# Two transformer blocks on one core: rest rows of experts in wide blocks, a merge branch split one stage ahead, fewer context columns

### What does this kernel compute?

```python
# first block, DEPTH = 1, so `last` is true and y_c is not used
prj_c = modulate(rmsnorm(ctx, norm1[layer]), sh1c, sc1c) @ w_in[layer]
prj_l = modulate(rmsnorm(x, norm1[layer]), sh1, sc1) @ w_in[layer]
y_c, hf_c, hb_c = ssd_mixer(z_c, xbc_c, dt_c, h_zero, h_zero, ...)
y_l, _, _ = ssd_mixer(z_l, xbc_l, dt_l, hf_c, hb_c, ...)
# in ssd_mixer
xbc = silu(depthwise_conv(xbc, conv_w) + conv_b)
xs, bm, cm = split(xbc, [D_SSD, D_SSD + SSD_GROUPS * SSD_STATE], axis=-1)
# in ssd_scan: cm meets only the outputs y, the carried state has none of it
chunk_states = einsum('bcqgn,bcqgrp->bcgrpn', bm, xd * decay_to_end[..., None])
y_off = einsum('bcqgn,bcgrpn->bcqgrp', cm, h_in) * exp(a_cs)[..., None]
# second block
y_a = s5_branch(...)
y_b = sgu_branch(...)
gates = sigmoid(xn @ w_gate[l] + b_gate[l])
merged = g_a * (y_a @ w_branch_a[l]) + g_b * (y_b @ w_branch_b[l])
h = h + gt1[:, None, :] * (merged @ w_out[l])
# both blocks: each token's row goes through the two experts chosen for it
hid = silu(xblk @ w1[e]) * (xblk @ w3[e])
return hid @ w2[e]
```

### Which lines change?

It has three parts. In both mixtures of experts the rest rows of an expert with more than 64 rows go into a wide block of that expert, and only an expert with at most 64 rows in all has a narrow block; wide blocks behind the last filled one are not gathered. In the first mixer's projection, the four chunks of C channels have two groups of columns instead of three (the chunks behind the step sizes had two before), so that the context's columns of C are no longer multiplied, drained or convolved. In the second mixer, branch b and the first half of its weights are loaded and split during the GLU products of the stage ahead, in memory that is kept for both stages; the merge loads and splits the other five units, and multiplies branch b of its first four steps ahead of branch a.

```diff
@@ -407,11 +407,11 @@
                     for t in range(1, T):
                         link(nc.vector.tensor_tensor(Tc[:, t, :], Tc[:, t - 1, :], ps_c[:, t - 1, :], ALU.add))
                     link(nc.vector.tensor_tensor(cnt[:, :], Tc[:, T - 1, :], ps_c[:, T - 1, :], ALU.add))
-                    nc.vector.tensor_scalar(cntb[:, 0:1], cnt[:, 0:1], float(SB), None, ALU.add)
-                    link(nc.vector.tensor_copy(cntb[:, 1:NE], cnt[:, 1:NE]))
-                    link(nc.vector.tensor_scalar(nbig[:, :], cntb[:, :], 1.0 / P, (P - 1.0 - SB) / P - 0.5 + 0.5 / P, ALU.mult, ALU.add))
+                    link(nc.vector.tensor_scalar(nbig[:, :], cnt[:, :], 1.0 / P, (P - 1.0) / P - 0.5 + 0.5 / P, ALU.mult, ALU.add))
                     link(nc.vector.tensor_scalar(nbig[:, :], nbig[:, :], ROUND, None, ALU.add))
                     link(nc.vector.tensor_scalar(nbig[:, :], nbig[:, :], -ROUND, None, ALU.add))
+                    link(nc.vector.scalar_tensor_tensor(out=nbig[:, :], in0=cnt[:, :], scalar=SB + 0.5, in1=nbig[:, :],
+                                                        op0=ALU.is_gt, op1=ALU.mult))
                     link(nc.vector.tensor_scalar(nbig[:, 0:1], nbig[:, 0:1], 1.0, None, ALU.max))
                     link(nc.vector.tensor_scalar(thr[:, :], nbig[:, :], float(P), None, ALU.mult))
                     link(nc.vector.tensor_tensor(nsml[:, :], cnt[:, :], thr[:, :], ALU.is_gt))
@@ -490,7 +490,9 @@
                     v.wait_ge(s_we, 1)
                     link(nc.vector.tensor_scalar(weight[:, :], ps_e, float(P), iota_p[:, 0:1], ALU.mult, ALU.add))
                     link(nc.vector.tensor_tensor(again[:, 1:NB], weight[:, 1:NB], weight[:, 0:NB - 1], ALU.is_equal))
-                    link(nc.vector.scalar_tensor_tensor(out=again[:, 1:NB], in0=iota_s[:, 1:NB], scalar=npair[:, 0:1],
+                    link(nc.vector.tensor_scalar(filled[:, :], n_sml, n_big, npair[:, 0:1], ALU.add, ALU.subtract))
+                    link(nc.vector.tensor_tensor(filled[:, :], filled[:, :], n_big, ALU.max))
+                    link(nc.vector.scalar_tensor_tensor(out=again[:, 1:NB], in0=iota_s[:, 1:NB], scalar=filled[:, 0:1],
                                                         in1=again[:, 1:NB], op0=ALU.is_ge, op1=ALU.add))
                     link(nc.vector.scalar_tensor_tensor(out=idx_w[:, 1:NB], in0=again[:, 1:NB], scalar=8.0 * NE * P,
                                                         in1=weight[:, 1:NB], op0=ALU.mult, op1=ALU.add))
...
@@ -844,6 +846,8 @@
                     link(nc.vector.scalar_tensor_tensor(out=nbig[:, :], in0=ps_n, scalar=1.0 / P, in1=nb0[:, :], op0=ALU.mult, op1=ALU.add))
                     link(nc.vector.tensor_scalar(nbig[:, :], nbig[:, :], ROUND, None, ALU.add))
                     link(nc.vector.tensor_scalar(nbig[:, :], nbig[:, :], -ROUND, None, ALU.add))
+                    link(nc.vector.scalar_tensor_tensor(out=nbig[:, :], in0=ps_n, scalar=SB + 0.5, in1=nbig[:, :],
+                                                        op0=ALU.is_gt, op1=ALU.mult))
                     link(nc.vector.tensor_scalar(nbig[:, 0:1], nbig[:, 0:1], 1.0, None, ALU.max))
                     link(nc.vector.tensor_scalar(thr[:, :], nbig[:, :], float(P), None, ALU.mult))
                     link(nc.vector.tensor_tensor(nsml[:, :], ps_n, thr[:, :], ALU.is_gt))
...
@@ -1677,8 +1683,11 @@
             return DT0, 2 * H
         return ((n - Z0) * P if n < F0 else DT0 + 2 * H + (n - F0) * P), P
 
+    def parts(n):
+        return 3 if n < NT or n == DT else 2
+
     order = [(0, 0), (1, 0), (0, 1), (0, 2), (1, 1), (1, 2)]
-    order += [(n, g) for n in range(2, NCH) for g in range(3 if n <= DT else 2)]
+    order += [(n, g) for n in range(2, NCH) for g in range(parts(n))]
     at = {ng: i for i, ng in enumerate(order)}
     done = [1 + max(i for (m, _), i in at.items() if m == n) for n in range(NCH)]
     tgroups = ((0, 4), (4, 4), (8, NC))
@@ -2032,13 +2041,14 @@
                         v.wait_ge(s_xc, m)
                     if 9 <= m < 13:
                         v.wait_ge(s_ch, m - 8)
+                    cols = OUTW if m < NT else SEQ
                     for k in range(CW):
                         w = cwb[:, k * NM + m:k * NM + m + 1]
-                        x_k = xpad[:, m % 2, k:k + OUTW]
+                        x_k = xpad[:, m % 2, k:k + cols]
                         if k == 0:
-                            link(nc.vector.tensor_scalar(cacc[:, :], x_k, w, None, ALU.mult))
+                            link(nc.vector.tensor_scalar(cacc[:, 0:cols], x_k, w, None, ALU.mult))
                         else:
-                            ins = nc.vector.scalar_tensor_tensor(out=cacc[:, :], in0=x_k, scalar=w, in1=cacc[:, :],
+                            ins = nc.vector.scalar_tensor_tensor(out=cacc[:, 0:cols], in0=x_k, scalar=w, in1=cacc[:, 0:cols],
                                                                  op0=ALU.mult, op1=ALU.add)
                             if k < CW - 1:
                                 link(ins)
...
@@ -2859,11 +2868,40 @@
 PI_IN = 3.1415925
 
 
-def merge(nc, ya_dram, yb_dram, gates, w_a, w_b, m_dram):
+def branch_ahead(nc, ctx, area, X, yb_dram, w_b):
+
+    flat = area[:, :, :, :].rearrange("p a j s -> p (a j s)")
+    U = M2 * 512
+    w_h, w_l = (flat[:, k * U:(k + 1) * U].rearrange("p (m n) -> p m n", m=M2) for k in range(2))
+    y_h, y_l = (flat[:, k * U:(k + 2) * U].rearrange("p (m s) -> p m s", m=M2) for k in (2, 4))
+    raw = [X[:, 2 * r:2 * r + 2, :].rearrange("p a d -> p (a d)").rearrange("p (m n) -> p m n", m=M2) for r in range(2)]
+    s_raw = [ctx.enter_context(nc.semaphore(f"ah_raw{r}")) for r in range(2)]
+    s_hi, s_lo = (ctx.enter_context(nc.semaphore(f"ah_{k}")) for k in ("hi", "lo"))
+    units = [(w_b.rearrange("(m p) n -> p m n", p=P)[:, :, 0:512], w_h, w_l)]
+    units += [(yb_dram[:, :, t], y_h[:, :, t], y_l[:, :, t]) for t in (slice(0, 512), slice(512, SEQ))]
+
+    def load(sp, u):
+        if u >= 2:
+            sp.wait_ge(s_lo, u - 1)
+        sp.dma_start(raw[u % 2], units[u][0]).then_inc(s_raw[u % 2], 16)
+
+    def high(act, u):
+        act.wait_ge(s_raw[u % 2], 16 * (u // 2 + 1))
+        nc.scalar.activation(units[u][1], raw[u % 2], ACT.Copy).then_inc(s_hi, 1)
+
+    def low(v, u):
+        v.wait_ge(s_hi, u + 1)
+        nc.vector.tensor_tensor(units[u][2], raw[u % 2], units[u][1].bitcast(F32), ALU.subtract).then_inc(s_lo, 1)
+
+    return (w_h, w_l), (y_h, y_l), load, high, low, s_lo
+
+
+def merge(nc, ya_dram, gates, w_a, w_b, m_dram, ahead, X):
 
     with ExitStack() as ctx:
-        wh, wl = (ctx.enter_context(nc.sbuf_tensor(f"mg_w{n}", [P, 2, 2, M2, 512], F32R)) for n in "hl")
-        yh, yl = (ctx.enter_context(nc.sbuf_tensor(f"mg_y{n}", [P, 2, M2, SEQ], F32R)) for n in "hl")
+        wh, wl = (ctx.enter_context(nc.sbuf_tensor(f"mg_w{n}", [P, 3, M2, 512], F32R)) for n in "hl")
+        yh, yl = (ctx.enter_context(nc.sbuf_tensor(f"mg_y{n}", [P, M2, SEQ], F32R)) for n in "hl")
+        s_ah = ahead[5]
         gs = ctx.enter_context(nc.sbuf_tensor("mg_gs", [P, 4, 2, 512], F32))
         acc = ctx.enter_context(nc.psum_tensor("mg_acc", [P, 4, 2, 512], F32))
         s_g = [ctx.enter_context(nc.semaphore(f"mg_g{r}")) for r in range(4)]
@@ -2871,20 +2909,32 @@
         s_mm, s_v, s_m = (ctx.enter_context(nc.semaphore(f"mg_{k}")) for k in ("mm", "v", "m"))
         steps = [(m, h) for m in range(D // P) for h in range(2)]
         w_v = [w.rearrange("(m p) n -> p m n", p=P) for w in (w_a, w_b)]
-        y_v = (ya_dram, yb_dram)
+        raw = [X[:, 2 * r:2 * r + 2, :].rearrange("p a d -> p (a d)") for r in range(3)]
+        assert 2 * D == M2 * 512
+        place = {(0, 0): 0, (1, 0): 1, (1, 1): 2}
+
+        def w_parts(n, k):
+            if (n, k) == (0, 1):
+                return ahead[0]
+            return wh[:, place[n, k], :, :], wl[:, place[n, k], :, :]
+
+        def y_parts(k):
+            return ahead[1] if k else (yh, yl)
 
         def w_unit(n, k):
-            return w_v[k][:, :, n * 512:(n + 1) * 512], wh[:, n, k, :, :], wl[:, n, k, :, :]
-
-        def y_unit(k, h):
+            return (w_v[k][:, :, n * 512:(n + 1) * 512], *w_parts(n, k))
+
+        def y_unit(h):
             tok = slice(h * 512, (h + 1) * 512)
-            return y_v[k][:, :, tok], yh[:, k, :, tok], yl[:, k, :, tok]
-
-
-        units = [w_unit(0, 0), y_unit(0, 0), w_unit(0, 1), y_unit(1, 0), y_unit(0, 1), y_unit(1, 1), w_unit(1, 0), w_unit(1, 1)]
-
-        needed = {(0, 0): 2, (0, 1): 4, (1, 0): 5, (1, 1): 6, (8, 0): 7, (8, 1): 8}
-        split_sync, split_scalar, split_vector, s_lo, _ = split_stream(nc, ctx, "mgs", units, M2 * 512, 3)
+            return ya_dram[:, :, tok], yh[:, :, tok], yl[:, :, tok]
+
+
+        units = [w_unit(0, 0), y_unit(0), y_unit(1), w_unit(1, 0), w_unit(1, 1)]
+
+        needed = {(0, 0): 2, (1, 0): 3, (8, 0): 4, (8, 1): 5}
```

(68 more changed lines are left out.)

### Where does the old version spend its time?

One profiled execution on the slowest core, in us unless ns is written; L12 is line 12 of the kernel. 1 busy time (PEld: TensorE's weight loads), 2 busy tenths in 40 slices (PEclk: granted clock), 3 DMA queues, 4 the chain that ended last, 5 costly groups with the idle time before them and its releaser, 6 DMA issues. The chain is left out here.

```text
span 2962.9 us, 39013 instructions
## 1 busy us (share of the span) xinstructions
PE 2657.0 (90%) x14546; PEld 2003.8 (68%) x14546; DVE 1818.5 (61%) x2245; ACT 1089.2 (37%) x1295; POOL 475.3 (16%) x468
## 2 busy tenths in 40 slices
PE   3999996988798799999997898998879799999998
PEld 2788785766477666667664687887658666666664
DVE  3766365896633676666665755772545766666665
ACT  4323222653312245445444421243222244444443
POOL 0000000000000133223323121121000122322232
PEclk6999998999899899999998999899989899999999
DMA  6652374687733699999996415543661599999996
GB/s 241 247 184 75 109 271 153 218 267 271 280 132 147 263 424 425 422 387 364 426 425 229 107 50 111 96 119 112 234 229 58 235 398 425 422 416 419 417 420 234
DMA packets 277633, 775.07 MB, mean 262 GB/s; under 512 B 39079, under 2 KB 161507, under 8 KB 231704
## 3 DMA queue, kind: packets, MB, share of 16 engines
q1 hardware_dynamic: 219248, 473.87, 44.3%
q0 software_dynamic: 29168, 241.21, 19.8%
q10 hardware_dynamic: 29112, 58.54, 5.4%
HBM read 698.39 MB, written 113.67 MB: 274 GB/s over the span
## 5 line engine op out<-in xcount | busy, mean ns | idle before, releaser
L1396 DVE TENSOR_TENSOR m_ringl<-m_wa,m_ringh 128x2048 fp32r<-128x2048 f32 x214 | 489.2, 2287 | 139.3 <-ACT m_ringh L1340 138.0
L1340 ACT ACTIVATE m_ringh<-m_wa 128x2048 fp32r<-128x2048 f32 x214 | 409.7, 1915 | 286.1 <-PE m_ps_y L1277 185.2
L1259 PE MATMUL m_ps_b<-m_wb,m_xTb 128*64 128x256 f32 x2240 | 253.4, 384 | 11.6 <-DMA m_wb<-in_w_dram 6.7
L1851 PE MATMUL xp_acc<-xp_xh,xp_wh 128*128 128x512 f32 (+3 forms) x600 | 223.4, 372 | 7.1 <-DVE xp_xl L2134 7.1
L1259 PEld LDWEIGHTS m_ps_b<-m_wb,m_xTb 128*64 128x64 f32 x2240 | 158.2, 138 | 103.0 <-issue 14.3
L1852 PE MATMUL xp_acc<-xp_xl,xp_wh 128*128 128x512 f32 (+3 forms) x600 | 221.0, 368 | 0.0
L1853 PE MATMUL xp_acc<-xp_xh,xp_wl 128*128 128x512 f32 (+3 forms) x600 | 220.8, 368 | 0.0
L3033 PE MATMUL xq_acc<-xq_xh,xq_wh 128*128 128x512 f32 x448 | 180.0, 402 | 13.6 <-PEq L3102 6.4
L3035 PE MATMUL xq_acc<-xq_xh,xq_wl 128*128 128x512 f32 x448 | 177.7, 397 | 0.0
L3034 PE MATMUL xq_acc<-xq_xl,xq_wh 128*128 128x512 f32 x448 | 177.5, 396 | 0.0
L1287 PE MATMUL m_ps_b<-m_wb,m_hTb 128*64 128x512 f32 x560 | 140.0, 638 | 24.6 <-DMA m_wb<-in_w_dram 17.5
(11 more groups left out here) (745 smaller groups left out, 5624.6 us busy)
## 6 DMA issues: line engine op xcount, KB each, us to landing
m_wb<-in_w_dram SPq DMA_DIRECT2D x102, 1024.0 KB, 23.7
m_wb<-in_w_eg_dram SPq DMA_DIRECT2D x36, 1024.0 KB, 17.9
m_wb<-in_w_eu_dram SPq DMA_DIRECT2D x36, 1024.0 KB, 24.7
m_wb<-in_w_ed_dram SPq DMA_DIRECT2D x36, 1024.0 KB, 21.8
yrows<-xp_steps SPq DMA_DIRECT2D x48, 512.0 KB, 6.8
mt_ring<-in_w_ada_dram SPq DMA_DIRECT2D x24, 1024.0 KB, 11.1
yrows<-m_yra ACTq DMA_DIRECT2D x35, 512.0 KB, 9.5
xp_mring<-in_w_mod_dram SPq DMA_DIRECT2D x32, 512.0 KB, 6.0
```

The source lines that it names most:

```text
L1259: last = nc.tensor.matmul(ps_b[c * SB:(c + 1) * SB, p // 2, :], xT_b[:, k, h * SB:(h + 1) * SB], w[:, k, c * HF:(c + 1) * HF], start=(h == ...
L1340: nc.scalar.activation(ring_h[:, h, :], w_a[p][:, h * WF:(h + 1) * WF], ACT.Copy).then_inc(s_wh, 1)
L1396: nc.vector.tensor_tensor(ring_l[:, h, :], w_a[p][:, h * WF:(h + 1) * WF], ring_h[:, h, :].bitcast(F32), ALU.subtract).then_inc(s_wl, 1)
L1851: nc.tensor.matmul(o, h, xh[:, j, a:a + w], start=(j == 0), stop=False)
```

### How fast was the old version?

| | value |
|---|---|
| median of 3 runs | 2975.8 us (2973.52 to 2979.39) |
| profiled execution, its own time | 2964.69 us |
| its span in the profile | 2962.9 us |
| PE busy | 2657.0 us (90%) |
| DVE busy | 1818.5 us (61%) |
| ACT busy | 1089.2 us (37%) |
| POOL busy | 475.3 us (16%) |
| HBM read, written | 698.39 MB, 113.67 MB |

### What was expected?

Each place had its own bound: TensorE idle before the merge, TensorE's product pace in the projection, weight loads in the expert loops. 11 + 11 + 9 = 31 us off 2975.8 gave 2945 us, range 2920 to 2968 us.

### Faster or slower?

The kernel now needs 1.2% less time.

The changed kernel takes 2935.0 us (median of 4 runs, 2933.9 to 2935.8) against 2975.4 us before (2973.5 to 2979.4): a ratio of 0.9875 (95% interval 0.9857 to 0.9892), 40.4 us less. The profiled executions differ by less, 2962.9 to 2934.0 us of span, because the profiled one of the kernel before was itself some 11 us shorter than its median.

The account below looks back on a forecast made before the run.

Parts of the forecast that it names:

- 11 us from the merge: Merge in the second mixer: splitting branch b beforehand lets TensorE start earlier, less a longer GLU tail; net gain 11 us.
- 11 us from the context's columns: First projection: 96 products of the context's C columns, at 0.115 us each, leave TensorE's path; gain 11 us.
- 9 us from the experts: Both expert loops: one or two spared gathers over both, and an unfilled last block; gain 9 us.
- price of 5 us: Expert loops: each spared 6.3 MB gather, 14.8 us of DMA, returns only what TensorE's pace allows, estimated 5 us.
- feared extra turn: Expert loops: wide blocks outnumber half of all blocks, adding a 32 us turn per loop; 2977 or 3009 us; slower 0.08.
- 12 us less idle TensorE: Merge start: TensorE starts near 2071 us, its first 48 products covering most of branch a's wait; about 12 us back.
- 2 us of later waits: Merge, after its start: later waits of TensorE shrink too, perhaps 2 us gained.
- 3 us lost in the GLU: GLU ahead of the merge: three more splits on ScalarE and VectorE, behind 1 MB loads, lengthen its tail some 3 us.

### Why was the prediction right, and in which steps it was not?

The prediction said 2945 us (2920 to 2968), as 11 us from the merge, 11 us from the context's columns and 9 us from the experts. The kernel takes 2935.0 us against 2975.4 us: faster as forecast, by 40 us where 31 us were forecast. Of the 9 us between the two, 6 to 7 us belong to the experts.

**Main cause.** The 40 us are the sum of three separate savings: weights of expert blocks that are no longer gathered, columns that are no longer multiplied, and a split that no longer keeps TensorE waiting. With each part undone alone, the changed kernel's 2935.0 us became 2951.3 us (experts), 2945.3 us (context) and 2945.6 us (merge): 16 + 10 + 11 = 37 us. The other 3 us lie inside the scatter of the kernel before, whose medians on three occasions were 2971.7, 2972.9 and 2975.4 us. The three kernels were timed on another occasion than the 2935.0 us; taken by their ratios to the kernel before instead (0.9932, 0.9920 and 0.9916 against 0.9875) the parts are 17, 13 and 12 us, 43 us in all. Each of these ratios has an interval of 7 to 9 us to either side. So the sum holds within the scatter, and the single parts are known less sharply than their digits; the traces bear out where each of them arises.

**The context's columns: right.** The step took 96 products of 256 columns at half the 0.23 us between products of 512 columns, 11 us on TensorE's path. The first pass of the projection takes 388.4 us from its first to its last product instead of 399.5 us, 11.1 us less, and with the columns put back alone it took 399.5 us again.

**The experts: the mechanism right, the number of gathers too small.** The step held that the loops are bound by weight loads and that a spared gather of 6.3 MB returns some 5 us of its 14.8 us of DMA time, with one or two spared and an empty last block besides. The bytes on GpSimd's queue, which gathers these weights, fell by 25.16 MB, four gathers. One of the four was that of an empty last block, and put back it cost nothing (2934.7 us against 2936.8 us for the changed kernel beside it). The other three returned 15.4 us by the two traces, 5.1 us each. The term was 9 where 15 to 16 us were measured. That the price of 5 us came so near is in part luck, since it is no constant: in the changed kernel with every wide block gathering again (2970.8 us), three gathers of filled blocks more in the first loop cost 25.5 us, over 8 us each if the empty block's is counted as nothing, and two in the second loop 8.2 us, 4 us each. The feared extra turn did not come: both traces have 18 and 17 turns.

**Why 5 us and not 14.8 us.** Only what reaches TensorE counts. These are TensorE's waits for weight loads in the first and in the second loop (us in total, times, longest), of the kernel before:

```profile
PE m_ps_b L1287 <- DMA m_wb<-in_w_ed_dram: 7.1, 3, 3.4
PE m_ps_b L1259 <- DMA m_wb<-in_w_eu_dram: 4.9, 2, 4.4
...
PE m_ps_b L1287 <- DMA m_wb<-in_w_dram: 17.5, 8, 3.4
PE m_ps_b L1259 <- DMA m_wb<-in_w_dram: 6.7, 4, 3.3
```

and of the changed one:

```profile
PE m_ps_b L1293 <- DMA m_wb<-in_w_ed_dram: 8.1, 3, 3.4
PE m_ps_b L1265 <- DMA m_wb<-in_w_eu_dram: 0.6, 1, 0.6
...
PE m_ps_b L1293 <- DMA m_wb<-in_w_dram: 11.7, 4, 3.4
PE m_ps_b L1265 <- DMA m_wb<-in_w_dram: 8.2, 4, 4.4
```

TensorE waited 17 times, 36.2 us in all, and in the changed kernel 12 times, 28.6 us. That is 7.6 us, half of the 15.4 us. The other half is the same work done faster: TensorE's 5614 products in the two loops were busy for 1020.4 us before and for 1012.6 us after, 7.7 us less. What slows them can be seen behind the longer waits. Two windows of the kernel before, from 1138.8 us and from 1194.6 us, begin where TensorE resumes after 2.24 and 4.40 us of waiting for a load:

```profile
1136.60:1138.80 2.20, 0.02 (x2) 0.00 (x0) 1.71 (x1) 0.10 (x1) 0.00 (x0) 1.00 1.00 425
1138.80:1143.00 4.20, 4.14 (x13) 1.42 (x14) 0.53 (x1) 0.00 (x0) 0.00 (x0) 0.59 0.97 410
...
1155.00:1190.00 35.00, 35.00 (x216) 23.99 (x212) 25.55 (x19) 16.39 (x11) 10.14 (x12) 1.00 1.01 424
1190.00:1194.60 4.60, 0.20 (x3) 0.00 (x1) 0.00 (x0) 0.00 (x0) 1.17 (x2) 0.91 1.02 431
1194.60:1199.00 4.40, 4.40 (x20) 2.48 (x21) 0.00 (x0) 0.38 (x1) 0.00 (x0) 0.50 1.03 436
```

A row is the window, its length, and the busy us and instructions of PE, PEld, DVE, ACT and POOL; the last three numbers are the granted clock, the DMA share and GB/s. After these two waits TensorE runs over 4 us at a granted clock of 0.59 and 0.50 (0.50 is its level of 1.2 GHz). At half the clock 4.4 us hold 2.2 us of work, so such a wait costs an estimated 2 us on top of its length. Not every wait does: in the kernel before the eight waits of 2.2 us and more were followed by 4.3 us at 0.50 to 0.68, and the nine shorter ones by 4.3 us at 1.00. In the changed kernel five waits were followed by such a slow stretch. At their clocks these stretches lost an estimated 14.0 us before and 8.8 us after, so they make up 5.2 of the 7.7 us; the rest is not accounted for, and no run isolated the clock's share. In the changed kernel with every wide block gathering, waits and loops grew together as well: 24 waits, 53.6 us in all, 25.0 us more than in the changed kernel, and loops 33.7 us longer. In the windows above the DMA engines stood at 410 to 436 GB/s all along. The Trainium skill, "DMA: Bandwidth & Descriptors", section "Specifications", gives 435 GB/s as the ceiling of the fabric; the loops' 425 GB/s agree with that as their bound. The same section puts the limit from HBM at about 358 GB/s for each core, half of what the two cores of a stack have together. The kernel runs on one core, and its trace goes beyond that figure; the measurement decides.

**The merge: right in its net, with two errors that partly cancel, which is luck.** The steps were 12 us less idle TensorE, perhaps 2 us of later waits, and 3 us lost in the GLU (a gated linear unit) of the stage ahead, net 11 us. Measured were 12.2 us, 3.5 us and 6.0 us, net 9.7 us; with this part undone alone the kernel took 2945.6 us, 10.6 us more. The step that was mis-sized is the loss in the GLU, 6.0 us instead of 3. Here is ScalarE in the changed kernel (start, us, line; in brackets how long the engine stood idle before it, and what ended that):

```profile
2042.37 1.92 ACT L2890 ACTIVATE x_area<-m_X 128x2048 fp32r<-128x2048 f32 x1 [2.55 <-DMA m_X<-in_w_branch_b_dram]
2044.19 0.61 ACT L3073 ACTIVATE xq_wh<-xq_raw 128x512 fp32r<-128x512 f32 x1
```

The early split waited 2.55 us for its load and then took 1.92 us, and the split of the GLU's third chunk of weights stood behind it on the same engine. GpSimd then made the low part, 2.85 us long where the kernel before shows at most 1.65 us, and TensorE waited 3.07 us, an estimated 1.2 us of it for that lengthening:

```profile
2047.79 0.79 PE L3088 MATMUL xq_acc<-xq_yh,xq_wh 128*128 128x512 f32 x1 [3.07 <-POOL xq_wl L3078]
2048.38 0.63 PE L3089 MATMUL xq_acc<-xq_yl,xq_wh 128*128 128x512 f32 x1
2048.81 0.63 PE L3090 MATMUL xq_acc<-xq_yh,xq_wl 128*128 128x512 f32 x1
```

The window over the products that follow, with columns as in the windows of the kernel before:

```profile
2048.50:2053.00 4.50, 4.50 (x12) 3.51 (x11) 4.44 (x3) 0.20 (x1) 3.20 (x1) 0.50 0.61 225
```

The prediction named only the splits and their loads, at 3 us, as what lengthens the GLU, and that is about the wait. Behind it came 13 products at 0.43 us apart instead of 0.23 us, at a granted clock of 0.50: 13 x 0.2 = 2.6 us more. Wait and clock together, 5.7 us, are nearly all of the 6.0 us.

**What the prediction did not have.** The spans of the two profiles differ by only 28.9 us. One reason is the front of the second mixer, from its first combined rows to its first GLU product: 441.7 us in the profile before, 446.2 us in the changed kernel's, with a granted clock of 0.93 and 0.88 in the stretch of 50 us behind its first 48 us. In this stage the change moves one buffer to another place. That is not the cause: with the merge's part undone, and the buffer where it was, the front took 445.3 us, and in all seven profiles of kernels with any part of the change it took 444.9 to 446.2 us. The one profile of the kernel before stands apart, and its execution was 11 us shorter than its median. Whether the front is as short in its other executions stays open, as they left no trace.

### What carries over to other kernels?

In a loop whose transfers run at 425 GB/s while TensorE is nearly full, count what a spared transfer returns by TensorE's waits for loads and by the stretches at the lower clock behind the longer ones, not by the transfer's own length: here 5 us on average for 14.8 us, 4 us to over 8 us by how many neighbours are gathered, and nothing for a transfer with no load behind it. When work is moved ahead into another stage's engine queues, place it behind the instructions that feed TensorE there (no run here tried that order): a wait of 3.1 us cost 5.7 us. To find what a change of several parts is made of, undo each part alone and look whether the differences add up to the whole, as 16 + 10 + 11 us did here to 40 us within the scatter of the runs; and time the whole change beside them.

### What did the runs show of the hardware?

A wait of TensorE can cost more than its length. In the experts' loops of the two profiles it waited 29 times for a load, each time out of 4 us at a granted clock of 1.00. Of the 14 waits of 2.2 to 4.4 us, 13 were followed by 4.3 us at a clock of 0.50 to 0.68; behind the fourteenth, 3.38 us long, the clock stayed at 1.00, as it did behind all 15 waits of 0.4 to 1.7 us. At the lower level products of 512 columns started 0.43 us apart instead of 0.23 us.

GpSimd's subtraction on 128x512 elements, which takes 1.29 to 1.65 us among the GLU products of the kernel before, took 2.85 and 3.20 us beside VectorE's subtractions of two SBUF operands in the changed kernel:

```profile
2044.88 2.85 POOL L3078 TENSOR_TENSOR xq_wl<-xq_raw,xq_wh 128x512 fp32r<-128x512 f32 x1 [8.27 <-ACT xq_wh L3073]
2048.78 3.20 POOL L3078 TENSOR_TENSOR xq_wl<-xq_raw,xq_wh 128x512 fp32r<-128x512 f32 x1 [1.04 <-ACT xq_wh L3073]
```

```profile
2044.32 2.29 DVE L2894 TENSOR_TENSOR x_area<-m_X,x_area 128x2048 fp32r<-128x2048 f32 x1 [3.24 <-ACT x_area L2890]
...
2048.56 2.29 DVE L2894 TENSOR_TENSOR x_area<-m_X,x_area 128x2048 fp32r<-128x2048 f32 x1
```

Each of GpSimd's two begins while one of VectorE's is under way and ends 1.1 us behind it. VectorE's next multiplication of two SBUF operands, 1.08 to 1.23 us long elsewhere in this stretch, takes 2.20 and 2.17 us beside them. The Trainium skill, "SBUF — State Buffer", section "SBUF: two separate sides", says that the two engines share one port pair as an exclusive lock for a whole instruction, for VectorE among others when it has two SBUF inputs and GpSimd reads SBUF too; these rows agree, with 1.2 to 1.9 us added to instructions of 1.3 to 1.65 us.
